# Two norms between the second out projection and its feed-forward, computed with tokens on the partitions

## The chip, the cores and the metric

The kernel runs on one core of one Trainium2 chip. The metric is the device time of one execution in microseconds. TensorE multiplies, ScalarE evaluates activations, VectorE does elementwise work, GpSimd a few small things, SyncE issues the loads. Each engine runs its own instruction list in order, and they meet only at semaphores.

## What is computed

A first block (retention, differential attention, convolution, a four-part feed-forward) makes `x`. The second block works on 512 tokens of 1024 features. What matters here is its end:

```python
y = _merge(o_na, o_mla, ga, gb, w_o_na[l], w_o_mla[l], w_out[l])
x = _residual(x, y, g[3], m[5], 1.0)      # x + gate*g * y/rms(y)
x = _residual(x, _swiglu(_modnorm(x, g[4], m[6], m[7]), ffn2_w1[l], ffn2_w3[l], ffn2_w2[l]),
              g[5], m[8], HALF_STEP)      # _modnorm: x/rms(x) * g*(1+scale) + shift
```

Two norms stand in a row between the out projection and the feed-forward. The first takes the root mean square of `y` over the features, the second that of the new `x`, which needs the first one's result.

## The kernel before

Activations lie with features on the partitions: a tensor of 512 tokens is 8 chunks (KC = 8) of 128 features by 512 token columns. A weight column block of 128 is a unit (`unit`, L787, its matmuls L801): 8 chunks (4 for w_o) with three matmuls each, as every fp32 product is made of a rounded high part and the rest (`hi*hi`, `hi*lo`, `lo*hi`), so 24 matmuls of 512 columns, or 12. Units are counted. Two accumulators G[0] and G[1] take turns (each has a spare half of 512 columns, as have A[0] and A[1]), and so do two slots of weights: SyncE loads `raw`, ScalarE rounds it to `w_hi` (`split`, L1472), VectorE makes `w_lo` (`split`, L2137). `unit_done` counts finished units, `evicted[slot]` emptied accumulators.

The order of the work around the change is written out by hand on each engine:

- Gate stage, 8 iterations: TensorE makes a gate unit (`H2H`/`H2L`, 24 matmuls) and a w_o unit (12); ScalarE and VectorE in `mla_merge` add up the merged input in `MH2`/`ML2`. X2, the residual stream, doesn't change here.
- Out projection, 8 units `U_OUT2`: ScalarE squares each result (`token_square`, L1521) and copies it to Y2 (L2088); VectorE adds the squares of the first seven (`token_add`, L2190).
- First norm: TensorE sums the squares over the features by products with a column of ones (`token_sums_added`, L822), four token blocks, one column each. ScalarE takes the root (`token_root`, L1532), VectorE the reciprocal (L2197), TensorE transposes the result from columns to rows of a whole tile, ROW[0] (`token_rows`, L785).
- Residual: VectorE scales Y2 chunk by chunk (L2659) and adds it to X2 (L2662). ScalarE squares each new chunk (L1521), TensorE sums them by products with ones (`token_sums`, L822); then root, reciprocal, and ROW[1].
- Second norm, `normed` and `scaled` (L2200): VectorE multiplies a chunk by ROW[1] (L2655), ScalarE modulates it (`modulate_chunk`, L1755) and rounds it to `H2H` (L1538), VectorE makes `H2L` (L2206), `ap_lo` counts these. The first feed-forward unit waits for each chunk of them in turn.
- Feed-forward (`swiglu`, U_FB): two units per output block `n` (`up`), then the down projection. Behind the units of `n` = 0 to 3, TensorE transposes one token block of X2 each (`x_rows`, 8 transposes) and ScalarE copies it to `xrow[t]` (L1858), where the tokens lie on the partitions. The last operations of the kernel (L3021) read them: they take the tokens on the partitions too. GpSimd zeroes Y2 (L2128) once the residual is done.

SyncE loads the weights for a unit when the low part of the unit before is made.

Of the kernel before, what the change touches and what calls it, by code (L numbers as in the profile page):

```python
# [29 lines left out]
P = 128  # L30
# [183 lines left out]
def build(nc, I, out):  # L214
    with ExitStack() as ctx:
# [224 lines left out]
        YG = at("y_gain", EE, [KC, SEQ])  # L440

# [74 lines left out]
        o_xt = sem("out_x_tr"); o_xc = sem("out_x_rows"); o_yg = sem("out_y_gain")  # L516
# [49 lines left out]
        OUT = [A[0], A[1], G[1], G[0]]  # L566
        ROW = [A[0][:, 512 * k:512 * k + SEQ] for k in range(2)]
# [214 lines left out]
        def _(pe):  # L782
# [353 lines left out]
            def x_rows(t):  # L1136

                if t >= 2:
                    pe.wait_ge(o_xc, t - 1)
                for c in range(KC):  # L1140
                    last = tr(A[t % 2][:, P * c:P * c + P], X2[:, c, P * t:P * t + P])
                last.then_inc(o_xt, 1)

            def y_rows(c):

                pe.wait_ge(o_yg, c + 1)
                if c == 0:
                    pe.wait_ge(o_xc, NT)
                for t in range(2):
                    last = tr(A[t][:, P * c:P * c + P], YG[:, c, P * t:P * t + P])  # L1150
                    if c == KC - 1:
                        last.then_inc(o_tr, 1)

            def swiglu(base, ap0, f0, ctx_sums=None):

                def up(part, n):
                    for e in range(2):
                        unit(count(base + 24 * part + e, (n, 2)), H2H, H2L, GS, ready=(ap_lo, ap0) if e == 0 else None)

                for part in range(2):  # L1160
                    up(part, 0)
                    if ctx_sums is not None:
                        sum_squares(ctx_sums[part], GC)
                    n0 = 1
                    if ctx_sums is None and part == 0:
                        x_rows(0)
                        n0 = NT
                        for n in range(1, NT):
                            up(part, n)
                            x_rows(n)  # L1170
                    with pe.Fori(n0, 8) as n:
                        up(part, n)
                    chunkwise(Count(base + 16 + 24 * part), UH2, UL2, GS, KC, Count(f0 + 8 * part))
                    unit(Count(base + 17 + 24 * part), UH2, UL2, GS)
                    with pe.Fori(1, 4) as i:
                        for e in range(2):
                            unit(Count(base + 16 + e + 24 * part, (i, 2)), UH2, UL2, GS)
                with pe.Fori(0, 6) as n:
                    for e in range(2):
                        unit(Count(base + 48 + e, (n, 2)), H2H, H2L, GS)  # L1180
                chunkwise(Count(base + 60), UH2, UL2, GS, 6, Count(f0 + 16))
                for n in range(1, KC):
                    unit(Count(base + 60 + n), UH2, UL2, GS, kc=6)
                    if ctx_sums is None:
                        y_rows(n - 1)
# [251 lines left out]
            with pe.Fori(0, KC) as n:  # L1437
                u = Count(U_GATE, (n, 2))
                unit(u, H2H, H2L, GS)
                pe.wait_ge(k_lo, 4)  # L1440
                unit(u + 1, ML_OH, ML_OL, GS, kc=4)
            for n in range(KC):
                unit(Count(U_OUT2 + n), MH2, ML2, GS, ready=(m_lo, KC) if n == 0 else None)
            token_sums_added(ss2, tm2)
            token_rows(0)
            for c in range(KC):
                token_sums(c, tm2)
            token_rows(1)
# [13 lines left out]
        def _(act):  # L1462
            for s in range(2):
                act.sem_inc(evicted[s], 1)

# [389 lines left out]
            def x_rows(part, t):  # L1855
                if part == 0 and t < NT:
                    act.wait_ge(o_xt, t + 1)
                    act.activation(xrow[t][:, :], A[t % 2][:, :], ACT.Copy).then_inc(o_xc, 1)  # L1858

# [211 lines left out]
            def mla_merge(u, n, kc):  # L2071
# [4 lines left out]
                split(u + 3, kc)  # L2076
                act.wait_ge(mg_add, val(turn(n, KC + 1, 1)))
# [6 lines left out]
            for n in range(KC):  # L2084
# [3 lines left out]
                act.activation(Y2[:, n, :], acc(G[u.slot], GS), ACT.Copy).then_inc(evicted[u.slot], 1)  # L2088
# [3 lines left out]
            for c in range(KC):  # L2092
                act.wait_ge(x2_out, 2 * KC + c + 1)
                token_square(c, X2[:, c, :], tm2, SEQ)
            token_root()
            for c in range(KC):
                modulate_chunk(2, 6, 0, c, tm2[c % 2][:, 0:SEQ], H2H)
            swiglu(U_FB, 76, True, x_rows)
# [4 lines left out]
        def _(pool):  # L2103
# [23 lines left out]
            pool.wait_ge(x2_out, 3 * KC)  # L2127
# [4 lines left out]
        def _(dve):  # L2132
# [870 lines left out]
            for n in range(KC):  # L3003
                if n < KC - 1:
                    split(Count(U_OUT2 + 2 + n))
                token_add(ss2[:, 0:SEQ], tm2, n)
            token_rooted()
            split(Count(U_OUT2 + 1 + KC))
            residual(1, ROW[0])
            toks[0] += KC  # L3010
            token_rooted()
            normed()
# [37 lines left out]
```

## Time and profile before

| | us |
|---|---|
| median of 3 runs | 2883.17 (2881.45 to 2883.65) |
| the profiled execution | 2881.29, its span 2879.5 |
| TensorE busy | 2805.4 (97%) |
| VectorE busy | 1497.4 (52%) |
| ScalarE busy | 1150.6 (40%) |
| GpSimd busy | 36.9 (1%) |

The stage that the change touches lies late in the span. The gate stage ends, and the out projection begins, at about 2415 us; the out projection ends at 2460, the feed-forward starts in earnest at 2496 and the kernel ends at 2879.5. Times in the rows are microseconds from the start of the span unless marked ns. A group of the chain is a piece of the path that ended last; x counts instructions. A plain fp32 product or a one-column product is two records. The granted clock is a share of 2.4 GHz. Matmuls overlap, so a record's duration is longer than the step from one to the next.

### The profile page before, as it was taken

What the parts mean: (1) busy time and instruction counts of PE and PEld (TensorE: products, weight loads), DVE (VectorE), ACT (ScalarE), POOL (GpSimd) and SP (SyncE); (2) the same over time, 40 slices, a digit from 0 to 9 for tenths busy, and PEclk for the clock granted to TensorE, in tenths of its full rate; (3) what the DMA queues carried; (4) which work ended last, traced back from release to release, by engine and by line L of the source; (5) the groups of instructions that cost most, each with busy time, mean ns of one, the idle gap of its engine ahead of it and who ended that gap; (6) DMA issues with size and microseconds to landing.
All of it is one profiled execution on the core that took longest, in us unless ns stands there. A gap on an engine that the chain in (4) does not pass through costs nothing.

```text
span 2879.5 us, 42738 instructions
## 1 busy us (share of the span) xinstructions
PE 2805.4 (97%) x14934; PEld 2319.0 (81%) x14934; DVE 1497.4 (52%) x2358; ACT 1150.6 (40%) x1781; POOL 36.9 (1%) x28
## 2 busy tenths in 40 slices
PE   8999999999999999999999999989999999899998
PEld 6888888789987788879998878887777778788887
DVE  3335455555665666667754384465455554433334
ACT  4323465432223332246643242355655443432223
POOL 0000000000000000000000000000000000000000
PEclk9999999999999999999999999989999999899999
DMA  4224212243443455536653333332121123133332
GB/s 117 73 66 132 87 52 58 88 124 117 124 139 103 137 156 163 156 110 183 179 164 90 95 94 95 88 101 59 49 54 43 45 59 99 55 92 94 95 89 88
DMA packets 504141, 288.82 MB, mean 100 GB/s; under 512 B 17593, under 2 KB 483978, under 8 KB 503898
## 3 DMA queue, kind: packets, MB, share of 16 engines
q1 hardware_dynamic: 504026, 287.33, 34.0%
q8 instruction: 67, 1.10, 0.2%
q14 instruction: 48, 0.39, 0.0%
HBM read 285.20 MB, written 2.10 MB: 100 GB/s over the span
## 4 chain that ended last, share of the span: by engine, by line
PE 75%; issue 19%; ACT 2%; DVE 2%; DVEq 0%; ACTq 0%; DMA 0%; POOL 0%; POOLq 0%; SPq 0%
PE unit_acc L801 68%; PE aux L785 2%; PE aux L1346 2%; PE unit_acc L1369 1%; PE aux L822 1%; PE aux L928 1%; PE aux L1231 1%; PE unit_acc L1251 1%; DVE w_lo L2137 1%; ACT w_hi L1472 0%; ACT w_hi L1776 0%; ACT h_hi L1538 0%; DVE tmp L2500 0%; ACT tmp L1755 0%; ACT na_v L1945 0%
## 5 line engine op out<-in xcount | busy, mean ns | idle before, releaser
L801 PE MATMUL unit_acc<-h_hi,w_hi 128*128 128x512 f32 (+1 forms) x2376 | 828.5, 373 | 14.4 <-DVE h_lo L2206 8.7
L801 PE MATMUL unit_acc<-h_lo,w_hi 128*128 128x512 f32 (+1 forms) x2376 | 807.6, 364 | 0.0
L801 PE MATMUL unit_acc<-h_hi,w_lo 128*128 128x512 f32 (+1 forms) x2376 | 807.0, 364 | 0.0
L2137 DVE TENSOR_TENSOR w_lo<-raw,w_hi 128x1024 fp32r<-128x1024 f32 (+2 forms) x409 | 488.0, 1193 | 473.6 <-ACT w_hi L1472 465.7
L1472 ACT ACTIVATE w_hi<-raw 128x1024 fp32r<-128x1024 f32 (+2 forms) x409 | 422.4, 1033 | 681.6 <-PE unit_acc L801 640.4
L801 PEld LDWEIGHTS unit_acc<-h_hi,w_hi 128*128 128x128 f32 x2376 | 425.6, 189 | 110.2 <-issue 18.6
L801 PEld LDWEIGHTS unit_acc<-h_hi,w_lo 128*128 128x128 f32 x2376 | 425.4, 189 | 76.4
L801 PEld LDWEIGHTS unit_acc<-h_lo,w_hi 128*128 128x128 f32 x2376 | 426.6, 189 | 69.9
L801 PE MATMUL unit_acc<-branch_hi,w_hi 128*128 128x512 f32 x448 | 177.7, 397 | 0.0
L801 PE MATMUL unit_acc<-branch_lo,w_hi 128*128 128x512 f32 x448 | 177.0, 395 | 0.0
L801 PE MATMUL unit_acc<-branch_hi,w_lo 128*128 128x512 f32 x448 | 176.9, 395 | 0.0
L2324 DVE SCALAR_TENSOR_TENSOR ada_sum<-ada_raw,silu_c,ada_sum 128x512 f32<-128x512 f32 x203 | 145.8, 749 | 17.6 <-issue 12.2
L801 PE MATMUL unit_acc<-u_hi,w_hi 128*128 128x512 f32 x352 | 139.8, 397 | 0.0
L801 PE MATMUL unit_acc<-u_lo,w_hi 128*128 128x512 f32 x352 | 139.0, 395 | 0.0
L801 PE MATMUL unit_acc<-u_hi,w_lo 128*128 128x512 f32 x352 | 139.0, 395 | 0.0
L801 PE MATMUL unit_acc<-ctx_h_hi,w_hi 128*128 128x256 f32 (+1 forms) x440 | 129.0, 293 | 4.4 <-DVE w_lo L2137 2.3
L801 PE MATMUL unit_acc<-ctx_h_hi,w_lo 128*128 128x256 f32 (+1 forms) x440 | 126.7, 288 | 0.0
L801 PE MATMUL unit_acc<-ctx_h_lo,w_hi 128*128 128x256 f32 (+1 forms) x440 | 126.6, 288 | 0.0
L801 PEld LDWEIGHTS unit_acc<-branch_hi,w_hi 128*128 128x128 f32 x448 | 84.1, 188 | 20.4 <-DVE w_lo L2137 0.3
L801 PEld LDWEIGHTS unit_acc<-branch_hi,w_lo 128*128 128x128 f32 x448 | 84.0, 187 | 20.5
L2593 DVE TENSOR_TENSOR w_lo<-raw,w_hi 128x1024 fp32r<-128x1024 f32 (+1 forms) x66 | 78.5, 1191 | 42.3 <-ACT w_hi L1776 42.2
L801 PEld LDWEIGHTS unit_acc<-branch_lo,w_hi 128*128 128x128 f32 x448 | 84.0, 188 | 20.2
(386 smaller groups left out, 3538.6 us busy)
## 6 DMA issues: line engine op xcount, KB each, us to landing
raw<-in_ffn_w_dram SPq DMA_DIRECT2D x180, 512.0 KB, 3.8
raw<-in_w_in_dram SPq DMA_DIRECT2D x142, 512.0 KB, 3.9
ada_raw<-in_w_ada_dram SPq DMA_DIRECT2D x72, 512.0 KB, 4.6
raw<-in_w_up_dram SPq DMA_DIRECT2D x32, 512.0 KB, 4.1
raw<-in_w_down_dram SPq DMA_DIRECT2D x32, 512.0 KB, 3.7
raw<-in_w_branch_dram SPq DMA_DIRECT2D x24, 512.0 KB, 3.7
raw<-in_ffn_w_dram SPq DMA_DIRECT2D x24, 384.0 KB, 3.2
raw<-in_w_out_dram SPq DMA_DIRECT2D x16, 512.0 KB, 3.6
```

The costliest lines, as they stand in the source:

```text
L785: return pe.transpose(dst, src, ident[k0:k0 + k, k0:k0 + k])
L801: last = pe.matmul(G[s][0:n, 512 * j:512 * j + m], w[:, k, 0:n], x[:, k, a:a + m], start=(k == 0 and i == 0), stop=(k == kc - 1 and i == 2))
L822: done = pe.matmul(dst[:, t:t + 1], src[:, P * t:P * t + P], ones[:, 0:1], start=(first and t == 0), stop=(last and t == NT - 1))
L928: last = pe.matmul(A[1][:, a:a + 1], s[:, c * P:c * P + P], ones[:, 0:1], start=True, stop=True)
L1231: last = pe.matmul(A[0][:, 512 * e + b:512 * e + b + 256], nq[r, P * t:P * t + P], k[r, k0:k0 + 256], start=True, stop=True)
L1251: last = pe.matmul(NA_OT[64 * e:64 * e + 64, P * t:P * t + P], nV[:, v, 64 * e:64 * e + 64], nT[:, e, j, :], start=(j == 0), stop=(j == 3))
L1346: last = pe.matmul(A[0][:, a:a + m], mq[0:QK, P * t:P * t + P], mk[0:QK, a:a + m], start=True, stop=True)
L1369: last = pe.matmul(MLA_OT[r:r + VD, P * t:P * t + P], mV[:, j, :], mT[t % 2][:, j, :], start=(j < 2), stop=(j >= 4))
L1472: act.activation(wh[v.slot][:, 0:kc, :], raw[v.slot][:, 0:kc, :], ACT.Copy).then_inc(hi_split, 1)
L2137: dve.tensor_tensor(wl[s][:, 0:kc, :], raw[s][:, 0:kc, :], wh[s][:, 0:kc, :].bitcast(F32), ALU.subtract).then_inc(lo_split, 1)
L2324: last = dve.scalar_tensor_tensor(out=s[:, :], in0=w, scalar=c, in1=s[:, :], op0=ALU.mult, op1=ALU.add)
L2593: dve.tensor_tensor(wl[s][:, 0:kc, :], raw[s][:, 0:kc, :], wh[s][:, 0:kc, :].bitcast(F32), ALU.subtract).then_inc(lo_split, 1)
```

## The change

X2 is transposed to token rows during the gate stage: behind each gate unit four transposes of one feature chunk go to A[0], and ScalarE copies them to `xr`. In the out projection ScalarE copies to Y2 with the residual gain as a scale, and halfway through the next unit TensorE transposes that chunk (`y2_rows`); VectorE copies it to `yr` (`y2_copy`). The last chunk follows the token sums.

With tokens on the partitions the reciprocal root is a number per partition. VectorE makes `xrow[t] = yr * rstd + xr` for each of four token blocks, 1024 columns wide; ScalarE squares it with a running sum along the row and takes the root. VectorE inverts that and writes a diagonal 128 x 128 matrix `dg` of it. TensorE multiplies: `xrow` block as the stationary side, `dg` as the moving one, which scales the tokens and turns the block back to features on the partitions in one plain fp32 product. Six feature chunks have places in the six free halves of PSUM (`ZB`), chunks 6 and 7 come behind the first two chunks of the first feed-forward unit. The modulation is shared: VectorE takes even chunks, ScalarE odd ones; ScalarE makes all high parts, VectorE all low ones. `x_rows` falls away in the feed-forward. GpSimd zeroes Y2 when the eighth chunk is copied. VectorE's split of the second feed-forward unit's weights moves to just before the fourth diagonal.

```diff
+        ZB = [t[:, a:a + SEQ] for t, a in ((A[0], 0), (A[0], 512), (A[1], 0), (A[1], 512), (G[0], 512), (G[1], 512))]
+        ZB += ZB[0:2]
...
@@ TensorE, first unit of the feed-forward (x_rows of n = 0 to 3 removed)
+                    if ctx_sums is None and part == 0:
+                        unit(Count(base), H2H, H2L, GS, part=(0, 2), ready=(ap_lo, ap0))
+                        z_chunk(6)
+                        z_chunk(7)
+                        unit(Count(base), H2H, H2L, GS, part=(2, KC), ready=(ap_lo, ap0))
+                        unit(Count(base + 1), H2H, H2L, GS)
...
@@ TensorE, gate stage, out projection, norms
-            with pe.Fori(0, KC) as n:
-                u = Count(U_GATE, (n, 2))
+            for n in range(KC):
+                u = Count(U_GATE + 2 * n)
                 unit(u, H2H, H2L, GS)
+                pe.wait_ge(xr_c, n + 1)
+                for t in range(NT):
+                    last = tr(A[0][:, P * t:P * t + P],
+                              X2[:, n, P * t:P * t + P])
+                last.then_inc(xr_t, 1)
                 pe.wait_ge(k_lo, 4)
                 unit(u + 1, ML_OH, ML_OL, GS, kc=4)
-            for n in range(KC):
-                unit(Count(U_OUT2 + n), MH2, ML2, GS, ready=(m_lo, KC) if n == 0 else None)
+
+            def y2_rows(n):
+
+                u = Count(U_OUT2 + n)
+                pe.wait_ge(evicted[u.slot], val(u.turns() + 2))
+                if n == 0:
+                    pe.wait_ge(xr_c, KC + 1)
+                if n >= 2:
+                    pe.wait_ge(yr_c, n - 1)
+                for t in range(NT):
+                    last = tr(ZB[n % 2][:, P * t:P * t + P], Y2[:, n, P * t:P * t + P])
+                last.then_inc(yr_t, 1)
+
+            unit(Count(U_OUT2), MH2, ML2, GS, ready=(m_lo, KC))
+            for n in range(1, KC):
+                unit(Count(U_OUT2 + n), MH2, ML2, GS, part=(0, 4))
+                y2_rows(n - 1)
+                unit(Count(U_OUT2 + n), MH2, ML2, GS, part=(4, KC))
             token_sums_added(ss2, tm2)
-            token_rows(0)
-            for c in range(KC):
-                token_sums(c, tm2)
-            token_rows(1)
+            rows[0] += 1
+            y2_rows(KC - 1)
+
+            def z_part(c, t):
+
+                return pe.matmul(ZB[c][:, P * t:P * t + P], xrow[t][:, P * c:P * c + P], dg[:, t, :],
+                                 start=True, stop=True)
+
+            def z_chunk(c):
+
+                if c == 6:
+                    pe.wait_ge(z_dve, 1)
+                if c == 7:
+                    pe.wait_ge(z_act, 1)
+                for t in range(NT):
+                    last = z_part(c, t)
+                last.then_inc(z_tr, 1)
+
+            pe.wait_ge(yr_c, KC)
+            for t in range(NT):
+                pe.wait_ge(z_dg, t + 1)
+                for c in range(6):
+                    part = z_part(c, t)
+                    if t == NT - 1:
+                        part.then_inc(z_tr, 1)
...
@@ ScalarE
+                act.wait_ge(xr_t, val(turn(n, 1, 1)))
+                act.activation(xr[:, :, bass.ds(n * P, P)], A[0][:, 0:SEQ].rearrange("p (t n) -> p t n", n=P),
+                               ACT.Copy).then_inc(xr_c, 1)
...
+            for t in range(NT):
+                act.wait_ge(x2r, t + 1)
+                act.activation(zjunk[:, :], xrow[t][:, :], ACT.Square, accum_out=zst[:, 0, t:t + 1])
+                act.drain()
+                act.activation(zst[:, 1, t:t + 1], zst[:, 0, t:t + 1], ACT.Sqrt, bias=eps_col,
+                               scale=1.0 / D).then_inc(z_root, 1)
+
+            def z_mod(c):
+
+                act.wait_ge(z_tr, c + 1)
+                if c > 3:
+                    act.wait_ge(ap_lo, nap[0] + c - 3)
+                act.activation(zbuf[c % 4][:, 0:SEQ], ZB[c], ACT.Identity, bias=ada[:, 6 * KC + c, 0:1],
+                               scale=gain[2][:, c, 0:1]).then_inc(z_act, 1)
+
+            def z_high(c):
+
+                if c % 2 == 0:
+                    act.wait_ge(z_dve, c // 2 + 1)
+                act.activation(H2H[:, c, :], zbuf[c % 4][:, 0:SEQ], ACT.Copy).then_inc(z_hi, 1)
+
+            for c in range(0, KC, 2):
+                z_mod(c + 1)
+                z_high(c)
+                act.drain()
+                z_high(c + 1)
...
@@ GpSimd
-            pool.wait_ge(x2_out, 3 * KC)
+            pool.wait_ge(yr_c, KC)
             pool.memset(Y2[:, :, :], 0.0).then_inc(y_zero, 1)
...
@@ VectorE
+            for n in range(KC - 1):
                 token_add(ss2[:, 0:SEQ], tm2, n)
+                split(Count(U_OUT2 + 2 + n))
+                y2_copy(n)
+            token_add(ss2[:, 0:SEQ], tm2, KC - 1)
+            y2_copy(KC - 1)
+            trows[0] += 1
+            dve.drain()
+            dve.wait_ge(tok_root, trows[0])
+            dve.reciprocal(tok_rstd[:, 0:NT], tok_std[:, 0:NT]).then_inc(tok_rec, 1)
+            dve.drain()
+            for t in range(NT):
+                dve.scalar_tensor_tensor(out=xrow[t][:, :], in0=yr[:, t, :], scalar=tok_rstd[:, t:t + 1], in1=xr[:, t, :],
+                                         op0=ALU.mult, op1=ALU.add).then_inc(x2r, 1)
+            for t in range(NT):
+                if t == NT - 1:
+                    split(Count(U_OUT2 + 1 + KC))
+                dve.wait_ge(z_root, t + 1)
+                dve.reciprocal(zst[:, 2, t:t + 1], zst[:, 1, t:t + 1])
+                dve.drain()
+                dve.tensor_scalar(dg[:, t, :], ident, zst[:, 2, t:t + 1], None, ALU.mult).then_inc(z_dg, 1)
...
+            z_mod(0)
+            z_mod(2)
+            for c in range(KC):
+                z_low(c)
+                if c in (1, 3):
+                    dve.drain()
+                    z_mod(c + 3)
```

## Rows read from the trace of the kernel before

**Rows 1.** The page, first part: busy time, share of the span and instructions by engine

```profile
PE 2805.4 (97%) x14934; PEld 2319.0 (81%) x14934; DVE 1497.4 (52%) x2358; ACT 1150.6 (40%) x1781; POOL 36.9 (1%) x28
```

**Rows 2.** Windows: length, busy PE, PEld, DVE, ACT, POOL, granted clock, DMA, GB/s

```profile
2440.00:2460.00 20.00, 20.00 (x88) 16.05 (x87) 7.67 (x8) 6.50 (x10) 0.00 (x0) 1.00 0.29 84
2460.00:2470.00 10.00, 6.03 (x36) 5.54 (x34) 6.28 (x10) 4.29 (x7) 0.00 (x0) 0.62 0.33 97
2470.00:2480.00 10.00, 10.00 (x49) 10.00 (x49) 5.92 (x9) 3.15 (x5) 3.51 (x1) 0.50 0.00 0
2480.00:2490.00 10.00, 6.29 (x18) 3.93 (x18) 6.17 (x10) 6.51 (x10) 0.00 (x0) 0.52 0.01 2
```

**Rows 3.** Chain that ended last, 2430 to 2560: start us, us, what

```profile
2466.96 13.83 PE aux L822 x64
...
2496.08 6.56 PE unit_acc L801 x27
2502.63 0.87 PE aux L785 x8
2503.51 11.20 PE unit_acc L801 x48
```

**Rows 4.** TensorE's timeline, hole's edges: start us, us, engine, line, instruction [idle before]

```profile
2459.74 0.39 PE L801 MATMUL unit_acc<-merged_hi,w_lo 128*128 128x512 f32 x1
...
2485.60 0.76 PE L801 MATMUL unit_acc<-h_hi,w_hi 128*128 128x512 f32 x1 [3.14 <-DVE h_lo L2206]
...
2489.58 0.43 PE L801 MATMUL unit_acc<-h_hi,w_lo 128*128 128x512 f32 x1
```

**Rows 5.** TensorE's timeline, earlier: transposes, first 512-column matmuls, plain fp32 products

```profile
19.56 2.59 PE L785 MATMUL aux<-const,x_rows 16*128 16x16 f32 x10 [0.21 <-ACT x L1552]
...
25.60 0.78 PE L801 MATMUL unit_acc<-h_hi,w_hi 128*128 128x512 f32 x1
...
28.69 0.40 PE L801 MATMUL unit_acc<-h_lo,w_hi 128*128 128x512 f32 x1
...
370.37 1.27 PE L1000 MATMUL aux<-diff_v,diff_pT 128*128 128x128 f32 x10
```

**Rows 6.** ScalarE's timeline: squares with row sums, out projection, modulate and split

```profile
7.46 1.06 ACT L1546 ACTIVATE row_squares<-x_rows 128x1024 f32<-128x1024 f32 x1 [0.73 <-DMA x_rows<-in_x_dram]
8.42 0.19 ACT L1546 ACTIVATION_READ_ACCUMULATOR row_squares<-x_rows 128x1 f32 x1
...
2432.67 0.59 ACT L2088 ACTIVATE y<-unit_acc 128x512 f32<-128x512 f32 x1
...
2461.91 0.26 ACT L1532 ACTIVATE tok_std<-aux,const 128x4 f32<-128x4 f32 x1 [0.65 <-PE aux L822]
...
2484.10 0.63 ACT L1538 ACTIVATE h_hi<-tmp 128x512 fp32r<-128x512 f32 x1
2484.64 0.80 ACT L1755 ACTIVATE tmp<-tmp,ada,gain 128x512 f32<-128x512 f32 x1
...
2487.69 0.80 ACT L1755 ACTIVATE tmp<-tmp,ada,gain 128x512 f32<-128x512 f32 x1
```

**Rows 7.** VectorE's timeline: reciprocal, copy to 128 columns, weight split, 512 columns

```profile
2205.43 0.15 DVE L2926 RECIPROCAL mla_stat<-mla_stat 128x1 f32<-128x1 f32 x1
2205.65 0.23 DVE L2928 COPY mla_rec<-mla_stat 128x128 f32<-128x128 f32 x1
...
2463.60 1.23 DVE L2137 TENSOR_TENSOR w_lo<-raw,w_hi 128x1024 fp32r<-128x1024 f32 x1 [1.21 <-PE aux L785]
2464.74 0.74 DVE L2659 SCALAR_TENSOR_TENSOR y<-y,res_gain,aux 128x512 f32<-128x512 f32 x1
...
2495.33 0.69 DVE L2206 TENSOR_TENSOR h_lo<-tmp,h_hi 128x512 fp32r<-128x512 f32 x1 [0.72 <-ACT h_hi L1538]
```

**Rows 8.** Timelines of GpSimd and of VectorE from 1373 us: memset and split beside it

```profile
1373.32 3.53 POOL L2115 MEMSET y<- 128x4096 f32 x1 [126.55 <-DVE x L2641]
...
1374.48 1.22 DVE L2593 TENSOR_TENSOR w_lo<-raw,w_hi 128x1024 fp32r<-128x1024 f32 x1
```

More of the change, by code:

```diff
@@ L440, in build @@
         YG = at("y_gain", EE, [KC, SEQ])
+        xr = at("x2_rows", EE, [NT, D])
+        yr = at("y2_rows", U2, [NT, D])
+        dg = at("z_diag", CQ + 2048 + 8192, [NT, P])
+        zst = at("z_stat", CQ + 20480, [3, NT])
+        zjunk = at("z_squares", E, [D])
+        zbuf = [tm2[0], tm2[1], rs2, ss2]
         G = [ps(f"unit_acc{s}", 1024) for s in range(2)]
@@ L1160, in swiglu @@
                 for part in range(2):
-                    up(part, 0)
+                    if ctx_sums is None and part == 0:
[4 more added lines that the diff above has]
+                        unit(Count(base + 1), H2H, H2L, GS)
+                    else:
+                        up(part, 0)
                     if ctx_sums is not None:
                         sum_squares(ctx_sums[part], GC)
[L1164 to L1171, printed above, removed]
+                    with pe.Fori(1, 8) as n:
                         up(part, n)
@@ L1464, in _ @@
                 act.sem_inc(evicted[s], 1)
+            act.sem_inc(xr_c, 1)
             def split(v, kc=KC, back=1):
@@ L1853, in swiglu @@
                         act.activation(YG[:, n, :], Y2[:, n, :], ACT.Copy, scale=resg[2][:, n, 0:1]).then_inc(o_yg, 1)
[L1855 to L1858, printed above, removed]
             def ctx_chores(part, n):
@@ L2087, in _ @@
                 token_square(n, acc(G[u.slot], GS), tm2, SEQ)
-                act.activation(Y2[:, n, :], acc(G[u.slot], GS), ACT.Copy).then_inc(evicted[u.slot], 1)
+                act.activation(Y2[:, n, :], acc(G[u.slot], GS), ACT.Copy, scale=resg[1][:, n, 0:1]).then_inc(
+                    evicted[u.slot], 1)
                 if n == KC - 1:
@@ L2091, in _ @@
                 split(u + 2)
[L2092 to L2098, printed above, removed]
+            for t in range(NT):
[19 more added lines that the diff above has]
+                z_high(c + 1)
+            nap[0] += KC
+            swiglu(U_FB, 76, True)
             token_root(TOK[1])
@@ L3002, in _, with y2_copy, z_mod, z_low @@
             mla_merge(Count(U_GATE + 2 * (KC - 1)), KC - 1, KC)
-            for n in range(KC):
-                if n < KC - 1:
-                    split(Count(U_OUT2 + 2 + n))
+            def y2_copy(n):
+                dve.wait_ge(yr_t, n + 1)
+                dve.tensor_copy(yr[:, :, P * n:P * n + P], ZB[n % 2].rearrange("p (t n) -> p t n", n=P)).then_inc(yr_c, 1)
+            for n in range(KC - 1):
                 token_add(ss2[:, 0:SEQ], tm2, n)
[L3007 to L3012, printed above, removed]
+                split(Count(U_OUT2 + 2 + n))
[17 more added lines that the diff above has]
+                dve.tensor_scalar(dg[:, t, :], ident, zst[:, 2, t:t + 1], None, ALU.mult).then_inc(z_dg, 1)
+            def z_mod(c):
+                dve.wait_ge(z_tr, c + 1)
+                dve.tensor_scalar(zbuf[c % 4][:, 0:SEQ], ZB[c], gain[2][:, c, 0:1], ada[:, 6 * KC + c, 0:1],
+                                  ALU.mult, ALU.add).then_inc(z_dve, 1)
+            def z_low(c):
+                dve.wait_ge(z_hi, c + 1)
+                dve.tensor_tensor(H2L[:, c, :], zbuf[c % 4][:, 0:SEQ], H2H[:, c, :].bitcast(F32),
+                                  ALU.subtract).then_inc(ap_lo, 1)
+            z_mod(0)
[5 more added lines that the diff above has]
+                    z_mod(c + 3)
+            dve.drain()
             dve.wait_ge(y_zero, 3)
```

12 lines of the change are left out of this document (3 added, 9 removed).

## The prediction

> **What bounds the kernel now.** I read the page's first part first: TensorE is busy 97% of the span, so almost everywhere the time is that of its matmuls, and work of other engines there costs nothing [rows 1]. The second view, the windows by stretch, shows where this fails: between the second out projection and its feed-forward TensorE is busy 6.03 of 10 us, then runs at a granted clock of 0.50, which is the 1.2 GHz level, having been at 1.00 (2.4 GHz) before [rows 2]. The third view, the chain of work that ended last, says what stands in that hole: 64 records of one-column products (the second norm's squares, 13.83 us), then a chain of scale, modulate, split over eight chunks that ends at 2496.08, and from there nothing but feed-forward matmuls, with 0.87 us of transposes after each of the first four pairs of units [rows 3]. TensorE's own timeline gives the edges: its last out-projection matmul starts at 2459.74, and at the pace of this clock (11.20 us for 48) it takes 0.233, so it is through at about 2459.97; the first feed-forward unit gets its last chunk at 2496.08 and needs 3 more matmuls (0.70), so it is through at 2496.78. The hole with that unit in it is 36.8 us, of which the unit needs 24 x 0.233 = 5.6 [rows 3, 4]. At most 31.2 us can be won here; what the change adds elsewhere to TensorE is paid in full.
>
> **The change, part 1: transposes that now run in the open.** Each gate iteration gets four 128x128 transposes of X2, each out-projection unit four of Y2. Eight such transposes cost 0.87 us on the chain [rows 3], so four cost 0.44. The gate stage pays 8 x 0.44 = 3.5. Of the Y2 groups seven are in the open (the eighth falls into the hole): 3.1. What goes is x_rows, 4 x 0.87 = 3.5. Net +3.1 us. Who waits: the Y2 transposes stand behind four chunks (12 x 0.233 = 2.8 us) of the next unit, and wait for ScalarE's copy of the unit before; that copy now has a scale per partition, but starts 0.5 us behind the unit's end and takes 0.59 (2432.67) [rows 6], with 0.1 for the scale, so it is over after about 1.3 us: no wait. The copies of the transposed chunks (ScalarE in the gate stage, VectorE in the out stage) have a whole iteration of 6 us or more before TensorE asks for them; ScalarE's sits between the split of the w_o weights and its wait for the merge sum, where it idled. The next weights are split while they run, so they add slack there. Cost of these: nothing; if I am wrong about the cover, each of the 15 groups could cost its wait.
>
> **Part 2: the hole, from the end of the last unit (2459.97 = 0).** Up to the first root nothing changes: the row-sum root ends at 2.20 [rows 6]. The last four Y2 transposes follow the sums: done at 2.5. VectorE copies them from PSUM, 0.69 by its other 512-column operations: 3.2. Reciprocal 0.15 to 0.2, drain: 3.5 [rows 7]. Then, in place of eight pairs of 512-column operations, four of 1024 columns; the two-input 1024-column operation takes 1.23 us and a following one starts 0.09 before its end [rows 7], so x rows come at 4.75, 5.9, 7.05, 8.2. In place of squares that feed one-column products (the 13.83 us), ScalarE squares each block and sums along the row itself: 1.06 and 0.19 for the accumulator, 1.15 together [rows 6], drain and a root of 0.25, about 1.4 a block: roots at 6.2, 7.6, 9.0, 10.4. The token-sum row transposes and their waits are gone.
>
> VectorE then makes the diagonals: reciprocal of one column 0.15, drain, a 128-column write 0.23 [rows 7], 0.46 together: 8.7, 9.15, 9.6. Ahead of the fourth stands the split of the next weights, 1.23 [rows 7]: 11.4. TensorE waits for none but the first, because its products are slower.
>
> **The products.** Five plain fp32 products of this shape took 1.27 us at 2.4 GHz with about 0.16 of tail in it: 0.22 each [rows 5]. At 1.2 GHz no row has this shape; its bounds are 0.22 (nothing lost) and 0.44 (everything doubled), and the nearest row at that clock, the one-column products at 13.83 / 32 = 0.43, lies at the upper end [rows 3], so I take 0.43. TensorE has idled since 2.5 and the clock is down, as before [rows 2]. When does it come back? Before, it did 4 us after the first 512-column matmul (that starts at 2485.60, and the one at 2489.58 is the first whose record is short, 0.43), and at the start of the kernel 3 us after (25.60 to 28.69); 13.8 us of one-column products, and transposes in a row before 25.6, did not bring it back [rows 4, 5]. The diagonal products keep the columns moving for the whole of their time, like the 512-column matmuls: I take that they bring it back, after 4 us, at 12.7. Then 9 products are done by then, the 10 up to the first chunk of block 4 take 2.2, and the first chunk of z is whole at 15.0, the second 0.22 later, the sixth at 16.1.
>
> **Modulate and split.** ScalarE now does two modulates' half (one chunk in two) and all high parts, VectorE the other modulates and the low parts. Per pair of chunks ScalarE has one modulate and two copies: start to start 0.72 + 0.68 + 0.54 = 1.94, from the present starts 2484.10 to 2484.64 (0.54 behind a copy) and durations 0.80 and 0.63 [rows 6]; VectorE has three of 0.69, about as much, so ScalarE sets the pace. First modulate at 15.3; last high part 7.85 later; last low part 0.7 more: 23.9. The two late chunks (6 and 7) are produced behind two chunks of the first unit: low part 1 at 18.0, 6 matmuls to 18.75, products to 19.65 and 20.5; VectorE wants the first at 20.0, ScalarE the second at 21.1. Both fit, with 0.3 to spare on the first. Three more matmuls after 23.9: unit 0 through at 24.6, where it was 36.8. Gain 12.2.
>
> **Sum.** -12.2 + 3.1 = -9.1 us; with a few tenths for hand-offs between engines that I took at nothing, -8.7. The profiled execution was 2881.3 us (span 2879.5), inside the range of the timed runs and 1.9 below their median of 2883.2; it would become 2872.6, and the median 2874.5. The feed-forward's first table load and the load of the weights behind the late split move with the stage: the split comes about 6 us later than it did (2463.60 before), its refill is wanted only after unit 0, some 13 us on.
>
> **Rivals.**
> (1) The clock stays at 1.2 GHz until the 512-column matmuls of the feed-forward. For it: no row shows 128-column fp32 products starting cold, and transposes did not bring it back [rows 5]. Then the first chunk is whole at 17.1; the six matmuls and eight products behind low part 1 take 2.6 + 3.4 before the clock rises part way, the late chunks miss their slot by about 1.5, and TensorE is left with 18 matmuls at 25: through at 29. Gain 7.8, net -4.7: 2878.5. That is 0.16%.
> (2) VectorE is held by GpSimd's zeroing of Y2, which now starts the moment the eighth copy is made, not in idle time. For it: it lasts 3.53 us, and it falls on the reciprocal that everything waits for. Against it: two-input operations were not touched by such a memset (1.22 us beside the 3.53 us one) [rows 8], and four of the five operations here are of that kind; no row shows a one-input operation, like the reciprocal, beside a memset. Cost 0 to 3.5: 2878.0 at its worst.
> The Trainium skill, "SBUF — State Buffer", section "SBUF: two separate sides", says that the port pair shared by the two is an exclusive lock against VectorE operations in a two-port mode, and against two-input ones only where GpSimd reads; by it the four large operations go free, as the row has it, and the reciprocal would wait the memset out if it runs in that mode.
> (3) Slower: the transposes put into the dense stretch let the clock fall there. Place: gate and out stage, some 112 us (8 x 36 and 8 x 24 matmuls); price: half of the time that is spent at 1.2 GHz; it takes 18 us at that level to eat the gain and 30 us to be 0.2% slower, say 2895. For it: the transposes at the start of the kernel left the clock down [rows 5]. Against: 0.87 us of transposes in every 12 left it at 1.00 after 2500 (the 11.20 us pieces have their full pace) [rows 3], and these groups are half as long.
> (4) It doesn't do what it says: block 4's wait, or the late chunks, serialise ScalarE and VectorE. If each pair takes the present 3.05 us (a modulate at 2484.64 and, two chunks on, 2487.69) instead of 1.94, +4.4 [rows 6]: 2879.
>
> **How the numbers follow.** Forecast 0.62; (1) 0.18; (2) 0.09; (3) 0.04; (4) 0.07. A difference of 0.2%, 5.8 us, is about what a measurement can tell from none. The forecast lies at -8.7, its own range is 2873 to 2877 (clock back after 3 to 7 us), so nearly all of it is faster; (1), (2) and (4) lie mostly within 0.2%, a few hundredths of each beyond: faster 0.66, same 0.28, slower 0.06. Range: up to (1) and (4), 2880; down to 2871.5, for a clock back at once and a faster pair.
>
> **What would show it.** Right: no one-column products between the two roots; products of dg at 0.43 then 0.22; the granted clock rising between 2472 and 2476 on the old scale; first feed-forward unit through about 25 us behind the last out-projection matmul; 0.44 us of transposes in 15 places and no idle before them; VectorE's reciprocal 0.2 us long at the memset. Wrong: TensorE idle in the gate stage behind ScalarE's copy, a pair time near 3 us, or a z product much over 0.43.

## The result and the profile after

| | before | after |
|---|---|---|
| median of the first comparison | 2880.92 (2877.52 to 2883.65, 6 runs) | 2870.76 (2869.76 to 2874.51, 6 runs) |
| ratio | | 0.9967, 95% interval 0.9955 to 0.9978 |
| median of a second one | 2879.40 (2875.85 to 2883.07, 14 runs) | 2872.78 (2868.17 to 2873.70, 9 runs) |
| ratio | | 0.9975, 95% interval 0.9965 to 0.9985 |
| profiled execution, span | 2881.29, 2879.5 | 2874.51, 2872.7 |

The kernel is faster by 7.2 to 9.5 us by the ratios. The forecast was 8.7 less, and the stages below show 8.5 to 9.0. But the forecast time, 2874.5, lies 3.7 us above the measured median of the first comparison, and the low end of its range, 2871.5, lies 0.7 above it. In the second comparison the same kernel's median is 2872.78, inside the range. Why the time moves so, is the main question of what follows.

First part of the page, the kernel after. TensorE is busy 7.2 us less, in a span that is 6.8 shorter [rows 1]:

```profile
PE 2798.2 (97%) x14958; PEld 2315.7 (81%) x14958; DVE 1495.3 (52%) x2357; ACT 1149.7 (40%) x1784; POOL 36.9 (1%) x28
```

The chain of work that ended last, 2415 to 2560, the kernel after: start us, us, what.

```profile
2459.49 0.44 PE aux L795 x4
2459.92 5.59 PE unit_acc L811 x24
2465.51 0.44 PE aux L795 x4
2465.95 2.78 PE unit_acc L811 x12
2468.73 1.74 PE aux L832 x16
...
2477.53 2.05 PE aux L1471 x8
...
2486.37 1.64 PE unit_acc L811 x6
2488.01 1.78 PE aux L1471 x16
2489.80 70.24 PE unit_acc L811 x301
```

The out projection's units have 0.44 us of transposes in their midst, with no wait before them. The 64 records of one-column products of [rows 3] are gone; 16 are left, for the first norm. The last pieces count most below: once the feed-forward has begun, the chain goes by TensorE alone, 6 matmuls, 16 records of products for the late chunks 6 and 7, then 301 matmuls.

TensorE's timeline, the kernel after, at the same places as [rows 4]: start us, us, engine, line, instruction, in brackets the idle time before it.

```profile
2468.57 0.95 PE L832 MATMUL aux<-const,ssq 128*128 128x1 f32 x8
...
2477.53 2.05 PE L1471 MATMUL aux<-z_diag,x_tok 128*128 128x128 f32 x8 [6.57 <-DVE z_diag L3091]
...
2486.37 0.47 PE L811 MATMUL unit_acc<-h_hi,w_hi 128*128 128x512 f32 x1 [1.31 <-DVE h_lo L3102]
...
2487.85 1.95 PE L1471 MATMUL aux<-z_diag,x_tok 128*128 128x128 f32 x16
2489.55 0.48 PE L811 MATMUL unit_acc<-h_hi,w_hi 128*128 128x512 f32 x1
```

The out projection ends at 2468.57, the scale of the list below. The first product with a diagonal starts 8.96 us later and the first feed-forward matmul at 17.80. The unit's other 18 matmuls start at 2489.55 without a gap, so it is through at 25.27.

Windows across the products, the kernel after (columns as in [rows 2]):

```profile
2474.00:2478.00 4.00, 0.47 (x2) 0.50 (x3) 3.77 (x9) 3.79 (x10) 1.27 (x1) 0.50 0.00 0
...
2480.00:2481.00 1.00, 1.00 (x7) 1.00 (x6) 0.00 (x0) 0.00 (x0) 0.00 (x0) 0.50 0.17 49
2481.00:2482.00 1.00, 1.00 (x9) 1.00 (x8) 0.00 (x0) 0.00 (x0) 0.00 (x0) 0.71 0.93 269
2482.00:2484.00 2.00, 2.00 (x20) 2.00 (x19) 0.02 (x1) 0.00 (x0) 0.00 (x0) 1.00 0.34 103
```

The granted clock is down (0.50, 1.2 GHz) when the products begin at 2477.53 and back at 1.00 (2.4 GHz) some 4.0 us later: 0.71 in the window from 2481 means that about 0.4 of it ran at the full clock, so it rose at about 2481.6. In between TensorE ran 128-column fp32 products and no 512-column matmul. In the traces `after_again` and `early` below the same step took about 4.4 and 4.2 us.

Timelines of ScalarE, VectorE and GpSimd in the hole, the kernel after:

```profile
2474.61 0.30 ACT L2138 ACTIVATE z_stat<-z_stat,const 128x1 f32<-128x1 f32 x1
...
2484.21 0.78 ACT L2146 ACTIVATE tmp<-aux,ada,gain 128x512 f32<-128x512 f32 x1 [5.08 <-PE aux L1471]
...
2486.12 0.76 ACT L2146 ACTIVATE ssq<-aux,ada,gain 128x512 f32<-128x512 f32 x1
...
2471.01 0.69 DVE L3069 COPY y_rows<-aux 128x512 f32<-128x512 f32 x1 [4.02 <-PE aux L795]
2471.79 0.18 DVE L3080 RECIPROCAL tok_rstd<-tok_std 128x4 f32<-128x4 f32 x1
2472.08 4.87 DVE L3083 SCALAR_TENSOR_TENSOR x_tok<-y_rows,tok_rstd,x_rows 128x1024 f32<-128x1024 f32 x4
...
2477.10 0.29 DVE L3091 TENSOR_SCALAR z_diag<-const,z_stat 128x128 f32<-128x128 f32 x1
...
2485.53 1.40 DVE L3102 TENSOR_TENSOR h_lo<-tmp,h_hi 128x512 fp32r<-128x512 f32 x2
...
2491.95 0.69 DVE L3102 TENSOR_TENSOR h_lo<-ssq,h_hi 128x512 fp32r<-128x512 f32 x1
...
2471.76 3.51 POOL L2191 MEMSET y<- 128x4096 f32 x1 [424.66 <-DVE y_rows L3069]
```

They give the steps of the hole one by one, from 2468.57: copy of the last Y2 chunk over at 3.13 (forecast 3.2), the fourth block of rows at 8.38 (8.2), the first root at 6.34 (6.2), the first diagonal at 8.82 (8.7), a pair of modulates 1.91 us from start to start (1.94), the last low part over at 24.07 (23.9). The reciprocal beside GpSimd's memset, begun 0.03 us behind it, took 0.18. The memset ends at 2475.27: the first three of the four 1024-column operations lie beside it and the fourth, from 2475.7, behind it, and all four took 1.28 us each.

One table holds the marks of every kernel that follows. All are start times in TensorE's timeline: g, the first matmul of the first w_o unit; the out projection's end, as the distance from g to the first one-column product; from there the first product with a diagonal and the end of the first feed-forward unit; the rest, from that to the end of the span; and the sum from g on.

| kernel | span | g | g to out end | first product | unit through | rest | g to end |
|---|---|---|---|---|---|---|---|
| before | 2879.5 | 2353.57 | 106.40 | | 36.90 | 382.63 | 525.93 |
| before_b | 2879.5 | 2353.52 | 106.40 | | 36.89 | 382.69 | 525.98 |
| before_c | 2875.6 | 2349.88 | 106.39 | | 36.77 | 382.56 | 525.72 |
| after | 2872.7 | 2356.13 | 112.44 | 8.96 | 25.27 | 378.86 | 516.57 |
| after_again | 2869.8 | 2353.02 | 112.44 | 8.95 | 25.42 | 378.92 | 516.78 |
| warm | 2866.7 | 2352.05 | 112.44 | 8.96 | 23.33 | 378.88 | 514.65 |
| early | 2871.8 | 2355.16 | 112.44 | 8.95 | 24.97 | 379.23 | 516.64 |
| norows | 2861.3 | 2350.77 | 106.40 | 8.95 | 25.01 | 379.12 | 510.53 |
| zero_late | 2869.2 | 2349.93 | 112.44 | 10.98 | 27.84 | 378.99 | 519.27 |
| act_mods | 2872.6 | 2353.42 | 112.44 | 8.96 | 27.73 | 379.01 | 519.18 |
| v2 | 2865.2 | 2351.66 | 112.44 | 7.76 | 22.26 | 378.84 | 513.54 |

From g on the change gives 8.9 to 9.4 us (525.7 to 526.0 against 516.6 to 516.8); each kernel repeats to 0.3. One group of X2 transposes lies ahead of g (0.42), so the change is worth 8.5 to 9.0. In the three columns of stages, `before` against `after`: +6.04 from g to the out projection's end, -11.6 in the hole, -3.77 in the rest. What moves by up to 6 us from one execution to the next is g.

### The profile page after: what moved, and what is told of

Read it like the earlier page. It is cut to its first block, busy times and chain, and to the rows that moved or that the text cites. A ratio compares the mean times of both kernels' runs of the same rounds, so it can differ in the third digit from the quotient of the medians.

```text
span 2872.7 us, 42778 instructions
## 1 busy us (share of the span) xinstructions
PE 2798.2 (97%) x14958; PEld 2315.7 (81%) x14958; DVE 1495.3 (52%) x2357; ACT 1149.7 (40%) x1784; POOL 36.9 (1%) x28
## 4 chain that ended last, share of the span: by engine, by line
PE 57%; issue 39%; DVE 2%; ACT 1%; DVEq 0%; POOL 0%; ACTq 0%; DMA 0%; POOLq 0%
PE unit_acc L811 50%; PE aux L795 2%; PE aux L1346 2%; PE unit_acc L1369 1%; PE aux L938 1%; PE unit_acc L1251 1%; PE aux L1231 1%; DVE w_lo L2200 0%; PE aux L1471 0%; ACT w_hi L1515 0%; DVE tmp L2563 0%; ACT na_p L1991 0%; ACT na_v L1983 0%; DVE ada_sum L2387 0%; DVE x_tok L3083 0%
## 5 line engine op out<-in xcount | busy, mean ns | idle before, releaser
L2387 DVE SCALAR_TENSOR_TENSOR ada_sum<-ada_raw,silu_c,ada_sum 128x512 f32<-128x512 f32 x203 | 145.8, 750 | 17.6 <-issue 12.2
L811 PEld LDWEIGHTS unit_acc<-branch_hi,w_hi 128*128 128x128 f32 x448 | 84.0, 188 | 20.5 <-DVE w_lo L2200 0.4
L811 PEld LDWEIGHTS unit_acc<-branch_hi,w_lo 128*128 128x128 f32 x448 | 84.0, 187 | 20.5
```

The costliest lines, as they stand in the source:

```text
L811: last = pe.matmul(G[s][0:n, 512 * j:512 * j + m], w[:, k, 0:n], x[:, k, a:a + m], start=(k == 0 and i == 0), stop=(k == kc - 1 and i == 2))
L2387: last = dve.scalar_tensor_tensor(out=s[:, :], in0=w, scalar=c, in1=s[:, :], op0=ALU.mult, op1=ALU.add)
```

## The experiments

**after_again: the same kernel once more.** No edit. Is the miss the change's, or the level's?

> The changed kernel once more, unchanged. Theory: the change saves 9.0 us from the start of the gate stage to the end (531.6 us before, 522.6 in the first trace), the same in every execution, and what is left of the difference is the run to run spread of the stages ahead of it, which the change does not touch (granted clock 0.91 in 300 to 320 us of the first trace of after, 1.00 before). Then the ratio is 0.9969 within 0.0005 and the gate stage to the end takes 522.6 within 0.4. Rival: the first profiled execution was slow in the changed part too and the change saves 10 us or more; then that stretch is under 522 and the ratio near 0.996.

Ratio 0.9975 (0.9965 to 0.9985), just above the 0.9964 to 0.9974 expected. From the first gate matmul (2346.99) to the end it takes 522.8 us, as expected, so the rival fell. The stages from g on repeat to 0.2 us, while g fell by 3.11 with nothing changed. Windows of 300 to 320 us, long before the touched stages, in `after` and then in `after_again` (columns as in [rows 2]):

```profile
300.00:320.00 20.00, 19.20 (x85) 15.66 (x84) 7.27 (x9) 5.14 (x7) 0.00 (x0) 0.91 0.34 100
```

```profile
300.00:320.00 20.00, 19.20 (x97) 16.03 (x96) 7.27 (x9) 6.32 (x9) 0.00 (x0) 1.00 0.35 101
```

TensorE is as busy in both, but at 0.91 it got 85 matmuls done where it got 97 at 1.00. A dip of the granted clock in a dense stretch, in one execution and not in the other, is one source of the spread; at 0.09 of 20 us it is worth some 1.8 of the 3.11. A second such place, again `after` and then `after_again`:

```profile
540.00:550.00 10.00, 7.72 (x40) 5.86 (x38) 3.48 (x15) 4.50 (x19) 1.01 (x1) 0.83 0.01 2
```

```profile
540.00:550.00 10.00, 6.48 (x37) 4.89 (x36) 3.63 (x10) 4.39 (x17) 1.01 (x1) 1.00 0.01 2
```

Take what the granted clock lacks to 1.00, times the length, in each window of 10 us from 0 to 2350, and add it up: an estimate of 28.9 us for `after` and 25.5 for `after_again`, 3.4 apart, as much as these two places give, beside the 3.11 of g. For the three traces of the kernel before it is 25.6, 25.7 and 20.4, with g at 2353.57, 2353.52 and 2349.88. So g is late where the clock lacked most, though not one for one (5.2 there for 3.69). No run forces a dip, and why the clock falls in one execution and not in the next stays open.

**warm: matmuls in TensorE's idle time.** Theory: the products start at 1.2 GHz because TensorE idled, and pay for it. Rival: products of this shape take 0.43 whatever the clock.

```diff
             y2_rows(KC - 1)
+            pe.wait_ge(lo_split, U_FB + 1)
+            for i in range(26):
+                pe.matmul(ZB[4][:, :], wh[Count(U_FB).slot][:, i % KC, :], MH2[:, i % KC, :], start=True, stop=True)
```

> 26 extra 512-column matmuls into a free half of PSUM fill TensorE's idle time ahead of the diagonal products; their result is overwritten. Theory: the products take 0.45 us at first because of the granted clock; at 2.4 GHz each takes 0.22, the first z chunk is whole 2.0 us earlier (13.4 instead of 15.4 us behind the last out projection matmul), the first feed-forward unit is through at 23.3 instead of 25.3, total -2.0 us. Rival: the products are slow for their shape or for their waits; then their steps stay and nothing is won.

TensorE's timeline, then one window, of warm:

```profile
2466.64 6.32 PE L1470 MATMUL unit_acc<-merged_hi,w_hi 128*128 128x512 f32 x26
2473.45 1.13 PE L1474 MATMUL aux<-z_diag,x_tok 128*128 128x128 f32 x8 [0.49 <-DVE z_diag L3094]
```

```profile
2470.00:2474.00 4.00, 3.51 (x18) 2.64 (x17) 3.77 (x9) 3.79 (x10) 1.20 (x1) 1.00 0.00 0
```

The fillers end 0.49 us before the diagonal comes, so they delay nothing (first product at 8.96, as before the edit). The granted clock stays at 1.00, the first eight records take 1.13 us instead of 2.05, and the unit is through at 23.33 instead of 25.27 to 25.42: 1.9 to 2.1 us from work whose result nobody reads. From g to the end it is the same 1.9 to 2.1. Ratio 0.9966 (0.9952 to 0.9979), against 0.9975 for the kernel without fillers; the intervals overlap, the marks don't.

**early: chunks 6 and 7 ahead of the first unit, one execution.** Theory: the late chunks' products only shift TensorE's work, and putting them in its idle time saves the part of it that stands behind low part 1.

```diff
-                    if ctx_sums is None and part == 0:
-                        unit(Count(base), H2H, H2L, GS, part=(0, 2), ready=(ap_lo, ap0))
-                        z_chunk(6)
-                        z_chunk(7)
-                        unit(Count(base), H2H, H2L, GS, part=(2, KC), ready=(ap_lo, ap0))
-                        unit(Count(base + 1), H2H, H2L, GS)
-                    else:
-                        up(part, 0)
+                    up(part, 0)
...
                     if t == NT - 1:
                         part.then_inc(z_tr, 1)
+            z_chunk(6)
+            z_chunk(7)
```

> The eight products of z chunks 6 and 7 stand ahead of the first feed-forward unit instead of behind two chunks of it. Theory: in the changed kernel TensorE itself ends the hole (6 matmuls, 8 products and 18 matmuls in a row after the first low part, 7.5 us), so with the products done while it waits, the unit ends with its last low part plus three matmuls: 24.8 instead of 25.3 us, -0.5. Rival: ScalarE and VectorE end it; then no gain.

TensorE's timeline of early:

```profile
2483.97 2.00 PE L1464 MATMUL aux<-z_diag,x_tok 128*128 128x128 f32 x16
2485.73 0.48 PE L811 MATMUL unit_acc<-h_hi,w_hi 128*128 128x512 f32 x1
...
2489.68 0.50 PE L811 MATMUL unit_acc<-h_hi,w_hi 128*128 128x512 f32 x1 [0.44 <-DVE h_lo L3097]
```

Now TensorE waits for low parts again (0.19 and 0.44 us), which it did not do with the late chunks behind the unit's first six matmuls: there its own backlog was the last thing. The unit is through at 24.97, 0.3 to 0.45 us sooner (expected 0.5), so the theory holds for the hole, but nothing of it is left from g to the end (516.64 against 516.57 and 516.78): the rest is 0.3 to 0.4 longer. Why, one execution can't say.

**norows: without the transposes of X2 and of the first seven chunks of Y2, one execution.** The copies stay, so its output is not the reference's. Theory: the in-line transposes cost their own 0.44 each and no wait. Rival: some of the groups wait for the copy.

```diff
-                for t in range(NT):
-                    last = tr(A[0][:, P * t:P * t + P],
-                              X2[:, n, P * t:P * t + P])
-                last.then_inc(xr_t, 1)
+                pe.sem_inc(xr_t, 1)
...
+                if n < KC - 1:
+                    pe.sem_inc(yr_t, 1)
+                    return
```

> Leaves out the transposes of X2 in the gate stage and the first seven of Y2 in the out projection (15 groups of four); the copies stay, so its output is not the reference's. Theory: they cost 0.42 us each in the open and hide or cause nothing: from the first gate matmul to the last out projection matmul 112.1 us as before the change instead of 118.5, -6.4 us. Rival: they also bring waits of ScalarE or VectorE with them (the copies remain here), so that less than 6.4 goes.

TensorE's timeline of norows, the two marks:

```profile
2350.77 0.40 PE L811 MATMUL unit_acc<-mla_oT_hi,w_hi 128*128 128x512 f32 x1
...
2457.17 0.95 PE L832 MATMUL aux<-const,ssq 128*128 128x1 f32 x8
```

106.40 us, to the hundredth what the kernel before takes, so the 6.04 us are the 14 groups behind g, 0.43 each, with no wait beside them. Nor did the clock fall; the same stretch in `after`, transposes and all:

```profile
2356.20:2468.50 112.30, 112.30 (x514) 90.96 (x513) 49.66 (x69) 45.40 (x63) 0.00 (x0) 1.00 0.32 91
```

The hole and the rest of norows are as in `after` within 0.3.

**zero_late: GpSimd's memset laid over the diagonals, one execution.** Rival (2) said that a one-input operation of VectorE, the reciprocal, would be held by it. The edit moves the memset to where the reciprocals and diagonals stand.

```diff
-            pool.wait_ge(yr_c, KC)
+            pool.wait_ge(x2r, 3)
```

> GpSimd zeroes Y2 behind the third x block instead of behind the eighth copy, so that its 3.5 us lie over the two-operand free, one-input writes of the diagonals (SBUF to SBUF, 128 columns). Times from the end of the out projection: memset 7.2 to 10.7, first diagonal written at 8.5 in the changed kernel. Theory from its trace, where the reciprocal ran 0.18 us beside the memset: VectorE is not held, first product at 8.95, unit through at 25.3, no change. Rival, by the Trainium skill, SBUF - State Buffer, section SBUF: two separate sides (exclusive lock against VectorE operations in a two-port mode): the diagonal waits for the memset, its record grows from 0.29 to some 2.4 us, first product at about 11.2 and unit through 2.2 us later.

Timelines of GpSimd and VectorE, zero_late:

```profile
2469.61 3.51 POOL L2191 MEMSET y<- 128x4096 f32 x1 [428.67 <-DVE x_tok L3083]
...
2470.66 0.16 DVE L3089 RECIPROCAL z_stat<-z_stat 128x1 f32<-128x1 f32 x1
2470.90 2.31 DVE L3091 TENSOR_SCALAR z_diag<-const,z_stat 128x128 f32<-128x128 f32 x1
2471.10 2.11 DVE L3089 RECIPROCAL z_stat<-z_stat 128x1 f32<-128x1 f32 x1
2473.31 0.29 DVE L3091 TENSOR_SCALAR z_diag<-const,z_stat 128x128 f32<-128x128 f32 x1
```

The first diagonal took 2.31 us instead of 0.29 and ended 0.09 behind the memset (2473.12); the second reciprocal stood behind it. The reciprocal 0.24 us ahead, in the memset too, took its 0.16. So my theory fell, and the rival's mechanism is real: the first product came at 10.98, the unit was through at 27.84, 2.4 to 2.6 us later. In the change as it stands the memset is over at 2475.27 and the first diagonal starts at 2477.10, so 1.8 us keep them apart, and what it does meet, a reciprocal and three two-input operations, it leaves alone. The Trainium skill, "SBUF — State Buffer", section "SBUF: two separate sides", says that the port pair shared by GpSimd and VectorE is an exclusive lock against VectorE operations in a two-port mode. The diagonal's 2.31 us agree with it; in which mode the diagonal and the reciprocal run, no run here shows.

**act_mods: all modulates on ScalarE, one execution.** Theory: ScalarE sets the pace of the pairs.

```diff
-                if c % 2 == 0:
-                    act.wait_ge(z_dve, c // 2 + 1)
...
             for c in range(0, KC, 2):
+                z_mod(c)
                 z_mod(c + 1)
+                act.drain()
                 z_high(c)
-                act.drain()
                 z_high(c + 1)
...
-            z_mod(0)
-            z_mod(2)
             for c in range(KC):
                 z_low(c)
-                if c in (1, 3):
-                    dve.drain()
-                    z_mod(c + 3)
```

> All eight modulations on ScalarE, VectorE keeps only the low parts. Theory: ScalarE sets the pace of this part, 1.90 us a pair in the changed kernel (modulate to modulate), and gets 0.67 more a pair: last low part at 26.8 instead of 24.1 us, first feed-forward unit through at 27.5 instead of 25.3, +2.2. Rival: TensorE's own backlog sets the end (7.5 us behind the first low part) and covers it, less than +1.

ScalarE's timeline, act_mods, the first modulate of each of the first three pairs, and a wait of TensorE:

```profile
2481.42 1.45 ACT L2143 ACTIVATE tmp<-aux,ada,gain 128x512 f32<-128x512 f32 x2 [5.02 <-PE aux L1471]
...
2484.01 0.76 ACT L2143 ACTIVATE rstd<-aux,ada,gain 128x512 f32<-128x512 f32 x1
...
2486.57 1.43 ACT L2143 ACTIVATE tmp<-unit_acc,ada,gain 128x512 f32<-128x512 f32 x2
...
2492.07 0.50 PE L811 MATMUL unit_acc<-h_hi,w_hi 128*128 128x512 f32 x1 [0.91 <-DVE h_lo L3098]
```

A pair takes 2.58 us instead of 1.90, and the unit is through at 27.73. Four pairs at 0.68 more would be 2.7; 2.3 to 2.5 arrive (expected 2.2), so the rival, under 1, fell. The shared modulation is worth that, and a pair's time does set the end of the hole once it is longer than TensorE's own work.

**v2: what the runs pointed to.** Fillers (21), the late chunks early, and a new order on VectorE, which alone is shown here:

```diff
...
+            for t in range(3):
+                x_block(t)
+            diagonal(0)
+            x_block(3)
+            diagonal(1)
+            split(Count(U_OUT2 + 1 + KC))
+            diagonal(2)
+            diagonal(3)
```

> warm and early together, and VectorE writes the first diagonal behind the third x block, the fourth x block behind it, the weight split ahead of the third diagonal. 21 filling matmuls. Sum by the rows: first product at 7.8 instead of 8.95, first z chunk whole at 12.9 instead of 15.4 us, last low part at 21.6, unit through at 22.3 instead of 25.3: -3.0 us against the changed kernel, -12 against before, ratio 0.9958. Rival: ScalarE, which roots block 4 at 10.55 in either order, or the fourth diagonal behind the split holds the last products, and no more than the 2.0 of the clock comes.

VectorE's and TensorE's timelines of v2:

```profile
2471.43 0.29 DVE L3090 TENSOR_SCALAR z_diag<-const,z_stat 128x128 f32<-128x128 f32 x1
2471.63 1.28 DVE L3082 SCALAR_TENSOR_TENSOR x_tok<-y_rows,tok_rstd,x_rows 128x1024 f32<-128x1024 f32 x1
...
2466.26 5.14 PE L1463 MATMUL unit_acc<-merged_hi,w_hi 128*128 128x512 f32 x21
2471.86 1.13 PE L1467 MATMUL aux<-z_diag,x_tok 128*128 128x128 f32 x8 [0.47 <-DVE z_diag L3090]
```

The first diagonal goes ahead of the fourth block, so the first product starts at 7.76 instead of 8.96; the unit is through at 22.26. Median 2867.03 against 2881.59 of before on the same chip, ratio 0.9951 (0.9937 to 0.9964). From g on it takes 513.54, 3.0 to 3.2 less than the change, so the rival, no more than the 2.0 of the clock, fell. The 1.0 to 1.2 beyond `warm` are the late chunks and the new order together; no run has the order alone.

**before_b and before_c: the kernel before against itself.** Theory: the absolute time moves from execution to execution ahead of g, by as much as the forecast missed.

> The kernel before, unchanged, timed against itself. Theory: one execution of it spreads over some 7 us (2876 to 2883), and the spread lies in the stages ahead of the gate stage, which the change does not touch; from the first w_o matmul to the end it takes 525.9 within 0.4 in every trace, as the changed kernel takes 516.6 to 516.8. Then the median that the forecast was set from (2883.2, three runs) was high by some 2 us. Rival: the last stages spread as well, and the 9 us read from one pair of traces are partly chance.

> The same once more, for a third trace of the kernel before: first w_o matmul between 2350 and 2356 us from the start, 525.9 within 0.4 from there.

before_b: median 2881.36 (2876.54 to 2883.79, 11 runs) beside 2879.97 (2877.59 to 2881.85, 15 runs) of the same kernel, ratio 1.0004 (0.9995 to 1.0013). before_c came at 2877.38; TensorE's timeline of it, the two marks:

```profile
2349.88 0.40 PE L801 MATMUL unit_acc<-mla_oT_hi,w_hi 128*128 128x512 f32 x1
...
2456.27 0.95 PE L822 MATMUL aux<-const,ssq 128*128 128x1 f32 x8
```

Its g lies 3.69 us ahead of that of the profiled execution that I predicted from (2353.57), its span is 3.9 shorter, and from g on the two differ by 0.21. The 2349.88 is 0.12 below the range expected; from g on both traces keep to the 525.9 within 0.4. The median of this kernel was 1.4 us apart in two sets of runs timed side by side.

## Why the prediction missed in its time, and which of its parts held

**The step that failed** is the last of the sum, "it would become 2872.6, and the median 2874.5", and with it the low end of the range. The -8.7 was hung on 2883.17, the median of three runs. Five medians of the kernel before, of 6 to 15 runs, are 2879.40 to 2881.59 (the 2880.92 among them contains those three runs), and its single executions go from 2875.85 to 2883.87. The profiled execution, 2881.29, was not inside the range of the three runs, as the forecast says, but 0.16 below the lowest. From 2880.92, the median measured beside the change, -8.7 gives 2872.2, which is inside the range; the measured 2870.76 leaves 1.5, within the interval of the ratio (-13.0 to -6.3 us). So of the 3.7 us missed, 2.25 are the baseline and 1.5 what the measurement leaves open: the changed kernel's own two medians lie 2.0 apart. The low end, 2871.5, was made of the clock and the pair alone and had no term for the level. That the profiled execution of the change, 2874.51, lay by the forecast was luck: its g was the latest in the table.

**The sum itself** came out near for a reason that is partly luck too: the transposes cost 0.4 less than forecast and the hole gave 0.6 less, of which the 0.4 set aside for hand-offs covers most.

**In-line transposes.** Forecast +6.6 for 15 groups less 3.5 for x_rows, net +3.1. Measured 6.04 and 0.42 for 15 groups, less 3.77 in the rest of the kernel: +2.7. Four x_rows at 0.87 [rows 3] are 3.5 of the 3.77; the other 0.3 was not traced, and single executions of the rest differ by as much. No group waits, and rival (3), a falling clock, did not occur: 1.00 over the whole stretch, and 106.40 in norows. Its price was also set wrong: by its own 30 us at the low clock it comes to 2889.5, not 2895. And what it was argued from, a low clock behind the transposes at the kernel's start [rows 5], two views tell differently: the 512-column matmuls there do start 0.43 us apart (26.17, 26.60, 27.03), but the windows give the granted clock of that stretch as 1.00.

**The hole.** Forecast 36.8 to 24.6, -12.2; measured 36.90 to 25.27, -11.6. The mis-sized term is its end. I let the last low part set it, with three matmuls behind, and that part was over at 24.07 (forecast 23.9). But the later end was that of TensorE's own queue: from its first feed-forward matmul on, 6 matmuls, 16 records of products and 18 matmuls are 1.48 + 1.70 + 4.29 = 7.47 us from 17.80, which ends at 25.27. I did not compare the two ends. By the forecast's times the queue would have ended at 24.7 (products to 20.5, then 18 x 0.233), only 0.1 behind the low part's end; of the other 0.6, 0.5 is that the first six matmuls were over at 19.28 instead of 18.75, because the chain started late (first chunk whole at 15.4 instead of 15.0) and TensorE began 0.15 us behind the low part that released it (2485.53 and 0.69 are 2486.22). With the queue emptied, in `early`, low parts end the hole at 24.97.

**The clock.** Right, with its number: back 4.0 us after the first product (forecast 4; 4.2 and 4.4 in two other traces), at 0.45 and then 0.22 to 0.23 a product (forecast 0.43 and 0.22). Rival (1) would have left 0.50 until the feed-forward. What the low clock costs is 1.9 to 2.1 us, by warm.

**GpSimd.** Rival (2) was wrong where it was put: the reciprocal took 0.18. Its mechanism was right one instruction later, at a TENSOR_SCALAR that no memset meets in the changed kernel. My reason against it, the row of a two-input operation beside a memset, held for two-input operations and said nothing of one-input ones.

**Rival (4)** did not occur: a pair took 1.90, and act_mods shows what 2.58 costs.

## What to carry to other kernels

Hang a forecast difference on many runs, and give the range a term for their spread: here the difference, read from marks inside the traces, repeated to 0.3 us, the level to 2 or 3. When a chain on other engines feeds a queue, add up the queue's own work behind each link as well, and take the later end. Where an engine whose clock falls in idle time is next on the path, independent work that ends just before it is needed can be worth its place: 2.0 us here.

## What the runs showed of the hardware that I had not expected

- A 128 x 128 fp32 TENSOR_SCALAR of VectorE, all in SBUF, waits out a GpSimd memset (2.31 us for 0.29); a RECIPROCAL of one or four columns beside such a memset does not (0.16 and 0.18), nor do two-input operations (1.28 us beside it and behind it).
- The granted clock rose from 0.50 to 1.00 while TensorE ran back-to-back 128-column fp32 products, 4.0 to 4.4 us after the first; before the change it stayed at 0.50 through 13.8 us of one-column products [rows 2, 3].
- In a kernel of one core, whole executions differ by 8 us (2875.85 to 2883.87), and the part ahead of g is late where the granted clock lacked most; one dip lies in a dense stretch (TensorE busy 19.20 of 20 us, clock 0.91 in one trace and 1.00 in the other).
